# A decoder trunk on eight cores: SyncE's queue reordered around the copies of u, and the sample's conv ahead of q

**Profile.** The page is one execution under the profiler, slowest core; times in us unless marked ns, Lnnn a source line. Parts: engine busy times, 40 slices in busy tenths (PEclk is TensorE's granted clock), DMA queues, the critical chain, the costliest instruction groups (busy, mean ns, idle before and its releaser), DMA issues.

```text
span 384.4 us, 7294 instructions; the slowest of 8 cores (368.3 to 384.4 us)
## 1 busy us (share of the span) xinstructions
PE 327.7 (85%) x2400; PEld 164.1 (43%) x2400; DVE 239.8 (62%) x467; ACT 162.8 (42%) x350; POOL 57.5 (15%) x112
## 2 busy tenths in 40 slices
PE   1499969698899999899899965999979996888992
PEld 0354634344444444458444522454424442344440
DVE  1655375368796747899873333499976305388974
ACT  3644622286132678416133563551623108561322
POOL 3272214000121400210022110012002001001011
PEclk9999979999999999999999996899989999899997
DMA  7999599999789999960019979711000098820014
GB/s 204 291 329 322 173 265 229 178 189 146 116 212 246 205 269 182 249 172 3 7 30 193 312 118 211 260 22 36 0 3 0 7 312 164 273 73 0 0 45 175
DMA packets 27636, 59.75 MB, mean 155 GB/s; under 512 B 3280, under 2 KB 13664, under 8 KB 27584
## 3 DMA queue, kind: packets, MB, share of 16 engines
q1 hardware_dynamic: 21456, 47.73, 44.5%
q0 software_dynamic: 5280, 10.87, 17.8%
q10 hardware_dynamic: 864, 0.69, 0.8%
HBM read 57.38 MB, written 12.34 MB: 181 GB/s over the span
## 4 chain that ended last, share of the span: by engine, by line
PE 45%; DVE 19%; DMA 16%; issue 10%; SPq 5%; ACT 2%; POOL 1%; DVEq 1%; ACTq 1%; POOLq 0%
PE pb L430 21%; PE pb L515 13%; DMA ud<-ubuf 6%; PE pb L440 5%; DMA u<-ud 5%; DMA szb<-xp 3%; DMA stg<-w_in 2%; DVE hT L1015 2%; DVE sza L1099 2%; DVE acc L1094 2%; DVE p L1055 2%; SPq L405 1%; SPq L401 1%; DVE cb L1082 1%; SPq L1527 1%
## 5 line engine op out<-in xcount | busy, mean ns | idle before, releaser
L430 PE MATMUL pb<-hT,win 128*128 128x512 bf16 (+1 forms) x816 | 186.8, 385 | 2.0 <-DVE hT L1015 1.7
L430 PEld LDWEIGHTS pb<-hT,win 128*128 128x128 bf16 x816 | 79.4, 101 | 96.2 <-issue 15.2
L515 PE MATMUL pb<-wout,u 128*128 128x512 bf16 x256 | 58.3, 387 | 4.5 <-DVE u L1103 2.1
L836 ACT ACTIVATE yq<-stg 128x1024 bf16<-128x1024 f32 x17 | 18.0, 1057 | 66.9 <-DVE stg L1156 66.9
L515 PEld LDWEIGHTS pb<-wout,u 128*128 128x128 bf16 x256 | 25.0, 99 | 36.0 <-issue 8.8
L440 PE MATMUL pb<-u,w 128*32 128x512 bf16 x384 | 27.2, 433 | 12.7 <-DMA u<-ud 12.7
L1046 DVE TENSOR_REDUCE nmx<-pb 128x2 f32<-128x512 f32 x32 | 20.6, 685 | 27.8 <-PE pb L451 27.8
L1156 DVE TENSOR_TENSOR stg<-stg,pb 128x512 f32<-128x512 f32 x34 | 23.0, 685 | 22.3 <-PE pb L515 10.9
L805 ACT ACTIVATE p<-pb,nmx 128x256 bf16<-128x256 f32 x64 | 29.7, 493 | 6.1 <-DVE nmx L1046 6.0
L1147 DVE SCALAR_TENSOR_TENSOR stg<-stg,rs,gfin 128x1024 f32<-128x1024 f32 (+1 forms) x18 | 21.9, 1223 | 10.5 <-POOL rs L1393 10.4
L1390 POOL TENSOR_SCALAR rs<-ss 128x1 f32<-128x1 f32 x17 | 4.6, 273 | 124.1 <-ACT yq L836 124.1
(11 more groups left out here) (152 smaller groups left out, 396.2 us busy)
## 6 DMA issues: line engine op xcount, KB each, us to landing
stg<-xp SPq DMA_DIRECT2D x16, 512.0 KB, 11.5
yp<-stg SPq DMA_DIRECT2D x15, 512.0 KB, 7.0
stg<-w_in SPq DMA_DIRECT2D x13, 512.0 KB, 11.6
xpr<-xp SPq DMA_DIRECT2D x12, 512.0 KB, 10.3
u<-ud SPq DMA_DIRECT2D x36, 135.0 KB, 5.9
win<-w_in POOLq DMA_DIRECT2D x3, 1024.0 KB, 24.9
stg<-w_mem SPq DMA_DIRECT2D x4, 512.0 KB, 9.6
wout<-w_out POOLq DMA_DIRECT2D x1, 2048.0 KB, 43.3
```

Of the source, the lines that this page charges most:

```text
L430: i = pe.matmul(p[:, cols], lhsT=win[:, c, k, :], rhs=hT[b % 2][:, k, cols], start=(k == 0), stop=(k == 7))
L515: i = pe.matmul(banks[t, half][:], lhsT=o[:, k, t * 128:(t + 1) * 128], rhs=wout[:, k, half * 512:(half + 1) * 512], start=(k == 0), stop= ...
L836: act.activation(out=yq[2], in_=x_res((b, t))[0], func=AF.Square, accum_out=ss2[:, n % 4:n % 4 + 1]).then_inc(c_sq2, 1)
```

**Timings so far.**

| what | before |
|---|---|
| median of 3 runs (lowest to highest) | 387.36 us (386.45 to 389.5) |
| profiled execution: its time, span of its slowest core (core 4) | 385.99 us, 384.4 us |
| spans of cores 0 to 7 | 368.3, 380.5, 380.9, 369.2, 384.4, 382.5, 369.4, 376.1 us |
| busy on core 4: TensorE, VectorE, ScalarE, GpSimd | 327.7, 239.8, 162.8, 57.5 us |
| TensorE's waits for u on core 4, core 0, core 6 | 12.7, 4.7, 7.6 us |
| granted clock of TensorE on core 4, 230 to 250 us, 322 to 345 us | 0.74, 0.93 |
| block 1: conv 0 starts, output projection starts (core 4) | 138.81, 185.40 us |
| block 2: the same | 229.72, 281.19 us |
| block 3: the same | 323.36, 367.10 us |

**Task.**

```python
h = rmsnorm(x, g_norm)
bg_a, cg_a, v_a, z_a, a_b, g_b, z_b, q_x, z_x = split(h @ w_in)
conv_a, new_ctx_a = causal_dwconv(ctx_a, cg_a * v_a, w_conv_a, b_conv_a)   # 3 taps
out_a = bg_a * conv_a * silu(z_a)
u_b = a_b * sigmoid(g_b)
conv_b, new_ctx_b = causal_dwconv(ctx_b, u_b, w_conv_b, b_conv_b)          # 31 taps
out_b = silu(layernorm(conv_b, ln_g, ln_b)) * silu(z_b)
out_x = cross_attn(q_x, mk, mv) * silu(z_x)
y = rmsnorm(x + concatenate([out_a, out_b, out_x]) @ w_out, g_final)
```

**Patch.** On TensorE, in block 2 (`SB + 1`), `conv_s` goes ahead of the two projections of q. On SyncE, in block 2 the writes and copies of u go ahead of the four stores of block 1's output; in block 3 they go ahead of three of the four stores of block 2's output (the first store and the load of the sample's residual, which takes its slot, stay in front). Block 1 keeps its order. The store `o_pb` of the last columns of u, which waited for the last u of block 3, moves from the end of block 2's round to behind the loop.

```diff
                 if b == 3:
                     out_proj(S, (0,))
+                if b == SB + 1:
+                    conv_s()
                 project(b, "q", 0)
                 project(b, "q", 1)
-                if b == SB + 1:
-                    conv_s()
                 project(b, "zx", 0)
...
                 if b:
-                    if b != 1:
-                        for t in range(4):
-                            store_y(b - 1, t)
                     if b == 3:
+                        store_y(b - 1, 0)
                         load_res(S, 0)
                     if b != 1:
                         for j in range(3):
                             u_out(sp, on, b, j)
                     u_in(sp, on, b)
+
+                    for t in range(1 if b == 3 else 0, 4):
+                        store_y(b - 1, t)
                     if b == 1:
-                        for t in range(4):
-                            store_y(b - 1, t)
                         for j in range(3):
                             u_out(sp, on, S, j)
...
-                if b == 2:
-                    on.wait_ge(v_glu, by3(3, 2))
-                    sp.dma_start(out=o_pb[:, :, :], in_=u32[:]).then_inc(d_small[1], 16)
+            on.wait_ge(v_glu, by3(3, 2))
+            sp.dma_start(out=o_pb[:, :, :], in_=u32[:]).then_inc(d_small[1], 16)
             on.wait_ge(v_cgv, by3(3, 2))
             sp.dma_start(out=o_pa[:, :, :], in_=cvh[:]).then_inc(d_small[2], 16)
```

**After the run.** The edit saved 3.3% of the run time.

The changed kernel takes 373.9 us (median; 371.86 to 375.92), against 386.9 us for the kernel before on the same chip: a ratio of 0.967, with a 95% interval of 0.957 to 0.978. The profiled execution took 373.37 us; its cores span 364.0, 369.6, 368.6, 371.7, 364.2, 369.6, 367.7 and 371.8 us, the slowest being core 7.

The account below looks back on a forecast made before the run. TensorE's waits for the shifted copies of the conv input (12.7 us) and slow convs (about 4.3) were the cost; block 2 giving about 8 and block 3 some 3 to 5, 387.4 - 12 = 375 us, 8 in 10 between 369 and 382.

Parts of the forecast that it names:

- The stores ahead of u delay it: SyncE, block 2: four 512 KB stores precede the writes of u; last write takes 16 us, copies back begin only at 224.29.
- The sample's conv would wait for nothing: TensorE, block 2: conv pulled ahead of q, reached near 211.3; its 12 copies, issued by 205.34, land some 5 us later.
- The early conv releases the copies of block 2 near 213: Block 2: the sample's conv ahead of q releases the copies near 213; they land by about 224, before conv 0 at 226.3.
- Block 2 gives about 8 us: Block 2: gain of about 8 us from ended waits and slow convs, as not all comes through.
- VectorE was said to have caught up after the late convs: Block 2: 51.5 us from conv 0 to output projection after a 3.45 us wait, against 46.6 in block 1.
- Block 3 gives 3 to 5 us: Block 3: u writes no longer queue behind four stores and the small output's wait; u there by 317, gain 3 to 5 us.
- The slowest core comes close to the three quick ones: Whole kernel: cores 0, 3 and 6 waited less and spanned 368 to 369 us; the slowest can come close to them.
- The way to slower: Block 2: sample's copies land late, TensorE stalls at low clock, postponed stores crowd copies of u; about 391 us, slower 0.03.

**Why the prediction was right, and where it was wrong.**

A stretch is here a part of one core's TensorE timeline: block 2's runs from the end of block 1's output projection to the third conv of block 2, block 3's from there to the third conv of block 3.

**The main cause.** The kernel went from 386.9 to 373.9 us because TensorE no longer waits for u, and two edits of SyncE's queue did all of it. First, in block 2 the writes and copies of u no longer stand behind four 512 KB stores: alone this gives 377.26 us against 385.4. Second, the small store of the last columns of u, and its wait for the last u of block 3, no longer stand ahead of that block's stores, loads and writes of u: alone this gives 378.06 us against 385.4. With these two together and nothing else the kernel took 369.48 us, against 386.08 before and 374.08 for the whole change on the same chip. The third part, the sample's conv ahead of q, costs some 3 to 5 us: with it alone taken back the kernel took 369.74 us (0.959 of the kernel before, against 0.967 for the whole change, with intervals that overlap), and with both it and the fourth part taken back the kernel was 4.6 us faster than the whole change on the same chip, with intervals that don't. The fourth, the reordered stores of block 3, brings nothing that shows: with the conv taken back the ratio was 0.959, and with the fourth part taken back too 0.957.

**The time.** 375 us was forecast, with 369 to 382 as the range, and 373.9 was measured. That the total came so close is in part luck, because two misses cancelled: the gain of the queue in block 2 was set too low (8 us, where the order of the queue is worth 11.7 on the slowest core), and a cost in the sample's conv was left out (5.9 us of block 2's stretch there).

**The stores ahead of u delay it: right for block 2.** On core 4 before, the first write of u was issued at 207.99 behind the stores and landed 16.2 us later. (The prediction said this of the last write; the chain of waits starts it at the first.) With the stores behind, the three writes landed 7.5 and 10.2 us after issue (median on cores 4 and 7; before 16.2 and 14.4), and the copies back began at 217.47 on the slowest core instead of 224.29; the prediction had the writes landed near 217. The Trainium skill says, in "DMA: Bandwidth & Descriptors", section "Queues, rings and completion order", that on each DMA engine descriptors of one issuing engine's ring are consumed in ring order; by that rule a write issued behind 2 MB of stores starts after them. The runs agree: turning the order around in block 2 alone took the mean wait there from 5.1 us to none. But four stores ahead do not make 16 us by themselves. In block 3 before, on core 4, the first write was issued at 311.06 behind four stores and a load issued from 306.87 on, and it landed after 6.60 us; the DMA engines had been all but idle before. In block 2 the copies for the sample's conv and GpSimd's loads were under way as well.

**The sample's conv would wait for nothing: wrong.** This step failed. The conv was to go ahead of q without a wait, reckoned from a landing of some 5 us after the last issue, and the median from issue to landing is indeed 4.7 us on the slowest core. But the conv needs the last of 12 copies: the chain of waits has 10.69 us from 204.36 to 215.05 for it. The trace of the kernel before had this already: of these 12 copies on core 4 the median landed after 4.9 us and the latest after 10.8. TensorE waited 0.8 to 3.7 us on every core, and on three of the eight (waits of 3.01, 3.20 and 3.65 us) its clock fell too, though not on one that had waited 3.24 us. On the slowest core of a second execution of the changed kernel, after a wait of 4.24 us, the granted clock was 0.83 and 0.60 of full speed in the two windows of 6 us after the conv was reached, which mixes its two levels of 2.4 and 1.2 GHz, and 32 matmuls took 9.36 instead of 7.07 us. In the kernel before, the two projections of q covered these us. With the conv put back behind q and all else as changed, the kernel took 369.74 us.

**The early conv releases the copies of block 2 near 213: wrong, and not needed.** The release came with the end of the stalled conv, at 216.2 on the slowest core, and the copies began at 217.47 once the first write had landed. Counted from the end of block 1's output projection the copies start after 17.7 us on average, and after 17.8 us with the conv behind q. There, on the slowest core, they were issued at 218.01, and TensorE reached the first conv at 227.56 without a wait.

**Block 2 gives about 8 us: mis-sized.** On the slowest cores its stretch went from 45.9 to 40.0 us, 5.9 us. Without the early conv it is 34.1 to 34.2 us, so the queue's order by itself is worth 11.7 us there. The waits of 7.8 us and the 3.1 us that two slow convs lost (3.30 and 3.61 instead of 1.91) came back in full. The prediction took something off because VectorE was said to have caught up after the late convs, and measured this from block 2's first conv to its output projection, 51.5 us against 46.6 in block 1. But 281.19, given as the start of block 2's output projection, is the start of its second half; the first began at 275.50. TensorE on core 4 before:

```profile
245.37 1.91 PE L440 MATMUL pb<-u,w 128*32 128x512 bf16 x32
...
275.50 3.61 PE L515 MATMUL pb<-wout,u 128*128 128x512 bf16 x16 [0.26 <-issue]
281.19 5.30 PE L515 MATMUL pb<-wout,u 128*128 128x512 bf16 x16 [2.08 <-DVE u L1103]
```

From the third conv (245.37) to the output projection it takes 30.1 us here, and 30.1 to 30.3 us on every core of every kernel run, with waits for u before it or without. So nothing was caught up there, and nothing had to be taken off.

**Block 3 gives 3 to 5 us: mis-sized.** It gave 6.5 us on the slowest cores (89.2 to 82.7 us), about the waits of 4.9 us and the 1.2 us that a slow conv lost there. The prediction named both the stores and the wait of the small output and did not tell them apart. It is the wait: with it gone and the four stores still in front of u, the mean wait in block 3 fell from 4.0 us to none, both alone and together with block 2's edit.

**The slowest core comes close to the three quick ones: right.** They spanned 368 to 369 us before; after, all eight span 364.0 to 371.8 us. The quick cores had waited 4.7 to 7.6 us for u, against 12.7 on the slowest, so the same edits evened them out. What is left of the spread is mostly older than block 2: block 1's output projection ends between 195.9 and 201.2 us. With the two edits alone the cores span 359.6 to 367.8 us, and from the end of that projection on seven of the eight take 165.4 to 165.6 us.

**The way to slower came half true.** It had the sample's copies landing late and TensorE stalling at a low clock ahead of q. The wait came on every core, the low clock on three of the eight. It had also the postponed stores crowding the copies of u; no conv of blocks 2 or 3 waited, so that did not happen.

**What to carry to other kernels.**

In a queue that is issued in program order look for a small transfer whose wait is for late data: everything behind it inherits the wait. Here one store of 32 columns held up 2 MB of stores, a load and the writes of u until 306 us, and moving it alone gave 2.1%. Data that another engine will stop for goes ahead of bulk stores that nobody waits for; but check whether the stores were late only because something ahead of them was. Before work is moved ahead on TensorE, take the landing of the last transfer it needs, under the load of that stretch and on the slowest core, not the median, and count what would cover it.

**What the runs showed of the hardware.**

- A stall can cost more than its length. A wait of 4.24 us was followed by 32 matmuls in 9.36 instead of 7.07 us, with the granted clock at 0.60 in the window behind it; after a wait of 3.45 us a conv took 3.30 instead of 1.91 us. After a wait of 0.82 us the same matmuls ran at full clock (core 4 after the change, 1.00 from 206 to 242 us). The length of the wait does not settle it: behind one of 3.24 us (core 2 after the change) 31 matmuls took 6.85 us, the full rate, and behind one of 2.47 us (core 3 of the second execution) 32 took 8.03. The Trainium skill, in "TensorE: Matmul & The Clock Gate", section "What's actually happening", describes a gate in TensorE's clock that engine activity releases; the trace agrees: the stall ended at 217.14 us, TensorE was busy throughout from 218 to 224 us, and from 224 to 230 us the granted clock was 1.00 again.
- The same kind of copy landed after 4.7 us in the median and after 10.7 us for the last, with the core's DMA engines busy 0.98 of the time from 206 to 212 us. GpSimd's loads of the samples' keys and values (512 KB each, 10.8 and 14.1 us to landing on that core) run in the same stretch; whether they are what delays the last copies wasn't tried.
- Stores ahead of u cost something in one place and nothing in another. In block 2, issued within 2.5 us right before the writes of u, with other transfers under way, they cost 5.1 us of waiting on average. In block 3, issued over 9.9 us as each tile was ready, they left u no wait; there the copies of u were also issued 14 us before the first conv (296.92 against 311.27), where block 2 had 2 us (224.29 against 226.3). Which of these makes the difference wasn't tried.
